# The short convolution on transposed u, with taps as a scale per partition on GpSimd, and the own rows of x copied inside SBUF by transfers

## Chip, cores and metric

The kernel runs on the 8 cores of one Trainium2 chip, one launch. The metric is the device time of the slowest core in microseconds (us). Each core works alone on one chunk of 64 tokens and one half of the MLP's output columns, and streams its own copy of the weights from device memory. All data are float32.

## What is computed

One layer: three mixers beside each other (chunked attention A, differential attention B, short gated convolution C), gated and projected, then an MLP. The change touches C and the residual x.

```python
def _short_gated_conv(bg, cg, xin, conv_w):
    u = cg * xin
    y = lax.conv_general_dilated(u, conv_w[:, None, :], window_strides=(1,), padding=[(2, 0)], ..., feature_group_count=C_WIDTH)
    return bg * y                      # causal, depthwise, width 3

h = _rms(x, norm1_g);  proj = h @ w_in                 # ... bg, cg, xc are columns of proj
gates = sigmoid(h @ w_gate + b_gate)
x = x + (g_a * out_a + g_b * out_b + g_c * out_c) @ w_o
x = x + square(relu(_rms(x, norm2_g) @ w_mlp1)) @ w_mlp2
```

With D = 2048 channels and 3 taps a channel, the convolution itself is small; it needs u at a token and at the two tokens ahead of it, which for a chunk's first two tokens lie in the chunk before (the halo).

## The kernel before

**Weights.** 304 tiles of 128x2048 (1 MiB each) come in one fixed order (`weight_loads`) through a ring `raw` of 8 slots. SyncE issues them; `wait_for_slot` (L309, L307) lets load n go when load n - 8 has been used. TensorE signals the use of a tile with `own_done`.

**Order of the work on TensorE.** Four pairs, each with 16 steps: an own step (`own_step`, L364: the 64 own tokens against 2048 columns, both column halves stacked on partitions 0-63 and 64-127) and a window step (256 tokens, weights split in a high and a low part: ScalarE rounds `w_hi`, L712, VectorE makes `w_lo`, L973; L388 to L390 are the three products). After the second pair comes the stream c_g, after the fourth the streams of `SOLO`: x_c, g_c, v_b, b_g, v_a0, o0, v_a1, o1, then up and down of the MLP. c_g and x_c carry four more matmuls a step for the halo (L377). g_c, b_g, v_a0 and o0 carry rounds of `mix_h` (L484 to L486). v_b is a stream of values (`value_step`, L500).

**Side work.** Small units (`pair_side`, `solo_side`) are put ahead of chosen steps. They write two PSUM banks by turns, in the order of the table `SIDE`; a unit waits until the bank's last content has been read (`before`), and its reader waits for the unit (`full_of`).

In c_g, the units `own_x` (k = 0, 1; L430) bring the 64 own rows of x onto both halves of the partitions by a product with a part of the identity; ScalarE evicts them to `x_own` (L900), and VectorE adds them to o1's result much later.

In v_b stand: six `spread_tap` (k = 0 to 5; L520), which spread a row of taps over the partitions, evicted by ScalarE to `taps` (L933); four `shift` (k = 6 to 9; L534, L536), which move u by one or two tokens with a shift matrix and bring in the halo with `to_front`; four `turn_probs` (k = 10 to 13; L401), each four 128x128 transposes. VectorE multiplies each shifted bank by its taps (`shift_out`, L1121), and GpSimd does the rest:

```python
nc.gpsimd.tensor_tensor(y[:, :], y[:, :], term, ADD).then_inc(conv, 1)
nc.gpsimd.tensor_tensor(term, u[:, :], taps[:, 2, :], MUL).then_inc(conv, 1)
nc.gpsimd.tensor_tensor(y[:, :], y[:, :], term, ADD).then_inc(conv, 1)
```

and later the product with the gate g_c. `values_b` on VectorE waits for these three (`conv`), since `term` and `branch` share memory, and `mix_c` waits for the fourth (`gated_c`).

Of the kernel before, what the change touches and what calls it, by code (L numbers as in the profile page):

```python
# [70 lines left out]
def build_trunk(nc, t):  # L71
# [37 lines left out]
    with ctx:  # L109
# [21 lines left out]
        to_front = sb("to_front", [P, 4, CHUNK + 1])  # L131
# [23 lines left out]
        def columns(array, widths):  # L155
# [3 lines left out]
        ident, gains_norm, gains, pick, lam_cols = columns(first, [P, 2 * KT, 4, 2, 4])  # L159
        norm_g = gains_norm.rearrange("p (i k) -> p i k", i=2)  # L160
        shift1, shift2, half_rows, pair_sum, ones, mask, sub_g = columns(
            consts, [P, P, P, CHUNK, CHUNK, WINDOW, 2 * HD])
# [8 lines left out]
        taps = wide  # L171
        scratch = s[:, :, :].rearrange("p m k -> p (m k)")
        term = branch = qT[:, :, :].rearrange("p m q -> p (m q)")
        gC = q
        x1, hid = spare[:, 0:HALF], spare[:, HALF:D]
        squares, tap_rows = hid, x1
# [27 lines left out]
        gateb_in, taps_in, rel_in = sem("gateb_in"), sem("taps_in"), sem("rel_in")  # L204
# [7 lines left out]
        front_set = sem("front_set")  # L212
# [17 lines left out]
        rel_ready, gated_c = sem("rel_ready"), sem("gated_c")  # L230
# [3 lines left out]
        CONV_STEPS = 3  # L234


        def units(name, n, first=0):
# [64 lines left out]
        def _(sp):  # L302
# [17 lines left out]
            def load_tap_rows():  # L320
                for j in range(3):
                    sp.dma_start(row_pair(tap_rows, j), t["c_conv_w"][j].rearrange("(h n) -> h n", h=2)) \
                        .then_inc(taps_in, 16)
# [13 lines left out]
            for n, at in enumerate(LOADS):  # L337
                if n >= RING:
                    wait_for_slot(n)
                rows, slot, full = weights[n * P:(n + 1) * P, :], raw[:, n % RING, :], raw_full[n % RING]  # L340
                if n < len(LOADS) - 1:
                    sp.dma_start(slot, rows).then_inc(full, 16)
                else:

                    sp.dma_start(slot[:, 0:HALF], rows[:, 0:HALF]).then_inc(full, 16)
                    sp.dma_start(slot[:, HALF:D], rows[:, HALF:D]).then_inc(last_full, 16)
                if at == ("own", 0, 3):
                    sp.dma_start(consts[:, :], t["consts"]).then_inc(consts_in, 16)
                elif at == ("own", 0, 9):
                    load_gate_biases()  # L350
                    load_tap_rows()
                elif at == ("own", 1, 9):
                    load_rel()
# [5 lines left out]
        def _(pe):  # L359
# [64 lines left out]

            def own_x(c):

                pe.wait_ge(*before("own_x", c))
                for h in range(2):
                    col = h * HALF + c * N
                    done = nc.tensor.matmul(bank_of("own_x", c)[h * CHUNK:(h + 1) * CHUNK, :], ident[:, CHUNK:P],  # L430
                                            x[:, NB - 1, col:col + N], start=True, stop=True)
                done.then_inc(full_of("own_x", c)[0], 1)
# [81 lines left out]
            def spread_tap(i):  # L514

                pe.wait_ge(taps_in, 16 * 3)
                pe.wait_ge(*before("taps", i))
                j, c = i // 2, i % 2
                pair = slice(j * ROW_STEP, j * ROW_STEP + 2)
                nc.tensor.matmul(bank_of("taps", i), half_rows[pair, :], tap_rows[pair, c * N:(c + 1) * N], start=True,  # L520
                                 stop=True).then_inc(full_of("taps", i)[0], 1)

            def shift(i):

                if i == 0:
                    pe.wait_ge(*own_acc_read("x_c"))
                    pe.wait_ge(halo_read, 2)
                    pe.wait_ge(front_set, 2)
                pe.wait_ge(*before("shift", i))
                c, back = i % 2, i // 2 + 1  # L530
                o = bank_of("shift", i)
                for h in range(2):
                    rows = slice(h * CHUNK, (h + 1) * CHUNK)
                    nc.tensor.matmul(o[rows, :], (shift1, shift2)[i // 2][:, rows], u[:, c * N:(c + 1) * N],  # L534
                                     start=True, stop=False)
                    done = nc.tensor.matmul(o[rows, :], to_front[:, 2 * h + c, 2 - back:2 - back + CHUNK], uh[:, :],  # L536
                                            start=False, stop=True)
                done.then_inc(full_of("shift", i)[0], 1)
# [165 lines left out]
        def _(act):  # L704
# [156 lines left out]
            for i in range(PAIRS):  # L861
# [34 lines left out]
                if i == AFTER_PAIR:  # L896

                    for c in range(2):
                        act.wait_ge(*full_of("own_x", c))
                        nc.scalar.activation(x_own[:, c * N:(c + 1) * N], bank_of("own_x", c), ACT.Copy) \  # L900
                            .then_inc(read_of("own_x", c)[0], 1)
# [26 lines left out]
            for i in range(6):  # L928
                if i == 0:
                    for j in (2, 3):  # L930
                        act.wait_ge(*read_of("scores_a", j))
                act.wait_ge(*full_of("taps", i))
                nc.scalar.activation(taps[:, i // 2, i % 2 * N:(i % 2 + 1) * N], bank_of("taps", i), ACT.Copy) \  # L933
                    .then_inc(read_of("taps", i)[0], 1)
# [32 lines left out]
        def _(dve):  # L967
# [118 lines left out]
            def values_b():  # L1086
# [3 lines left out]
                dve.wait_ge(conv, CONV_STEPS)  # L1090
# [22 lines left out]
            def shift_out(i):  # L1113
                if i == 0:
                    for j in (4, 5):
                        dve.wait_ge(*read_of("taps", j))
                dve.wait_ge(*full_of("shift", i))
                c = i % 2
                dst, tap = ((y, 1), (term, 0))[i // 2]
                cols = slice(c * N, (c + 1) * N)  # L1120
                nc.vector.tensor_tensor(dst[:, cols], bank_of("shift", i), taps[:, tap, cols], MUL) \  # L1121
                    .then_inc(read_of("shift", i)[0], 1)
# [21 lines left out]
            def mix_c():  # L1144

                dve.wait_ge(*stream_done("b_g"))
                dve.wait_ge(gated_c, 1)
# [85 lines left out]
            for i in range(4):  # L1233
                shift_out(i)
            for i in range(4):
                probs_low("pT_a", i)

# [14 lines left out]
            for c in range(2):  # L1252
                dve.wait_ge(*read_of("own_x", c))
# [27 lines left out]
        def _(pool):  # L1281
# [3 lines left out]
            nc.gpsimd.memset(to_front[:, :, :], 0.0).then_inc(front_set, 1)  # L1285
            pool.wait_ge(front_set, 1)
            pool.wait_ge(first_in, 16)
            nc.gpsimd.tensor_copy(to_front[:, :, 0:2], ident.rearrange("p (j c) -> p j c", j=4)[:, :, HALO - 2:HALO]) \
                .then_inc(front_set, 1)

# [4 lines left out]
            def convolve():  # L1295

                for i in (2, 3):
                    pool.wait_ge(*read_of("shift", i))
                nc.gpsimd.tensor_tensor(y[:, :], y[:, :], term, ADD).then_inc(conv, 1)
                pool.wait_ge(conv, 1)  # L1300
                nc.gpsimd.tensor_tensor(term, u[:, :], taps[:, 2, :], MUL).then_inc(conv, 1)
                pool.wait_ge(conv, 2)
                nc.gpsimd.tensor_tensor(y[:, :], y[:, :], term, ADD).then_inc(conv, 1)
# [13 lines left out]
            pool.wait_ge(conv, CONV_STEPS)  # L1317
            pool.wait_ge(gate_done, 3)
            nc.gpsimd.tensor_tensor(y[:, :], y[:, :], gC[:, :], MUL).then_inc(gated_c, 1)
# [3 lines left out]
def first_columns(norm_gains, gains, lam, part):  # L1323

    pick = np.repeat(np.eye(2, dtype=np.float32)[part:part + 1], P, 0)
    return np.concatenate([np.eye(P, dtype=np.float32), norm_gains, gains, pick, lam], 1)


def constants(mask, sub_g):
# [3 lines left out]
    same_half = i[:, None] // CHUNK == i[None, :] // CHUNK  # L1333
    shift1 = np.eye(P, k=1) * same_half
    shift2 = np.eye(P, k=2) * same_half
# [4 lines left out]
    parts = [shift1, shift2, half_rows, pair_sum, np.ones((P, CHUNK))]  # L1340
# [93 lines left out]
```

## Time and profile before

| what | value |
|---|---|
| median of 3 runs | 1007.17 us (1007.06 to 1009.99) |
| the profiled execution's own time | 1004.95 us |
| its span on core 0, the slowest | 1003.4 us |
| spans of the 8 cores | 997.3 to 1003.4 us |
| moved by DMA on core 0 | 323.57 MB, mean 322 GB/s |

A profile shows one execution. Busy times say how much an engine did, not what it held up: for that one asks what each engine waited for, and in which stretch of the span. Here the stretches differ much, so views by window are used: time runs from the span's start, and c_g begins at 186 us, g_c at 461, v_b at 516, b_g at 560.7, v_a0 at 616, o0 at about 644 and o1 at about 690 us.

### The profile page before, as it was taken

What the parts mean: (1) busy time and instruction counts of PE and PEld (TensorE: products, weight loads), DVE (VectorE), ACT (ScalarE), POOL (GpSimd) and SP (SyncE); (2) the same over time, 40 slices, a digit from 0 to 9 for tenths busy, and PEclk for the clock granted to TensorE, in tenths of its full rate; (3) what the DMA queues carried; (4) which work ended last, traced back from release to release, by engine and by line L of the source; (5) the groups of instructions that cost most, each with busy time, mean ns of one, the idle gap of its engine ahead of it and who ended that gap; (6) DMA issues with size and microseconds to landing.
All of it is one profiled execution on the core that took longest, in us unless ns stands there. A gap on an engine that the chain in (4) does not pass through costs nothing.

```text
span 1003.4 us, 11180 instructions; the slowest of 8 cores (997.3 to 1003.4 us)
## 1 busy us (share of the span) xinstructions
PE 892.4 (89%) x4332; PEld 409.1 (41%) x4332; DVE 160.2 (16%) x210; ACT 202.7 (20%) x448; POOL 32.0 (3%) x21
## 2 busy tenths in 40 slices
PE   3999999999999999899999999998877787666666
PEld 1555555323555555223446546655322222121121
DVE  2332322103322222203011302100100000000000
ACT  2242542321524522612120110100000000000000
POOL 0000100110000100100001200000000000000000
PEclk9999999999999999999999999999888888999999
DMA  8999999999999989989999999999999999999997
GB/s 255 344 346 333 341 297 337 342 335 312 309 321 330 318 287 311 302 256 314 314 295 324 336 346 341 305 299 336 338 351 334 341 345 347 336 344 346 335 342 252
DMA packets 46571, 323.57 MB, mean 322 GB/s; under 512 B 5036, under 2 KB 6188, under 8 KB 7736
## 3 DMA queue, kind: packets, MB, share of 16 engines
q1 hardware_dynamic: 46520, 322.86, 96.0%
q8 instruction: 36, 0.59, 0.2%
q14 instruction: 15, 0.12, 0.0%
HBM read 322.57 MB, written 0.26 MB: 322 GB/s over the span
## 4 chain that ended last, share of the span: by engine, by line
PE 69%; DMA 28%; ACT 1%; issue 1%; DVE 0%; SPq 0%; DVEq 0%; ACTq 0%
DMA raw<-weights_dram 28%; PE acc_own L364 21%; PE acc_win L364 8%; PE acc_win L388 7%; PE acc_win L389 6%; PE acc_win L390 6%; PE acc_win L500 4%; PE side L484 3%; PE acc_win L377 3%; PE side L485 2%; PE side L486 2%; PE side L401 2%; PE acc_own L500 1%; PE side L458 1%; PE side L511 1%; PE side L520 1%
## 5 line engine op out<-in xcount | busy, mean ns | idle before, releaser
L364 PE MATMUL acc_own<-raw,own_h 128*64 128x512 f32 x896 | 219.5, 611 | 7.0 <-DMA raw<-weights_dram 5.5
L364 PE MATMUL acc_win<-raw,kT 128*64 128x512 f32 x512 | 136.7, 658 | 51.6 <-DMA raw<-weights_dram 51.0
L973 DVE TENSOR_TENSOR w_lo<-raw,w_hi 128x1024 fp32r<-128x1024 f32 x64 | 78.2, 1225 | 223.9 <-ACT w_hi L712 223.9
L388 PE MATMUL acc_win<-w_hi,hT_hi 128*128 128x512 f32 x256 | 108.8, 425 | 2.9 <-DVE w_lo L973 2.9
L712 ACT ACTIVATE w_hi<-raw 128x1024 fp32r<-128x1024 f32 x64 | 67.2, 1054 | 195.1 <-PE acc_win L390 150.1
L364 PEld LDWEIGHTS acc_own<-raw,own_h 128*64 128x64 f32 x896 | 56.2, 138 | 114.1 <-issue 112.8
L389 PE MATMUL acc_win<-w_hi,hT_lo 128*128 128x512 f32 x256 | 102.1, 399 | 0.0
L390 PE MATMUL acc_win<-w_lo,hT_hi 128*128 128x512 f32 x256 | 101.1, 395 | 0.0
L364 PEld LDWEIGHTS acc_win<-raw,kT 128*64 128x64 f32 x512 | 38.4, 145 | 143.7 <-issue 143.6
L364 PE MATMUL acc_own<-raw,kT 128*64 128x512 f32 x256 | 68.3, 655 | 29.3 <-DMA raw<-weights_dram 29.2
L388 PEld LDWEIGHTS acc_win<-w_hi,hT_hi 128*128 128x128 f32 x256 | 48.5, 189 | 64.8 <-issue 55.7
L364 PE MATMUL acc_win<-raw,own_h 128*64 128x512 f32 x256 | 63.7, 630 | 1.9 <-ACT own_h L804 1.9
L390 PEld LDWEIGHTS acc_win<-w_lo,hT_hi 128*128 128x128 f32 x256 | 48.7, 190 | 11.7
L389 PEld LDWEIGHTS acc_win<-w_hi,hT_lo 128*128 128x128 f32 x256 | 48.7, 190 | 8.3
L364 PEld LDWEIGHTS acc_own<-raw,kT 128*64 128x64 f32 x256 | 19.3, 144 | 76.7 <-issue 76.7
L1278 DVE TENSOR_TENSOR kT<-acc_win,kT 128x512 f32<-128x512 f32 x1 | 0.7, 692 | 282.0 <-PE acc_win L364 282.0
L484 PE MATMUL side<-w_hi,hT_hi 128*128 128x512 f32 x96 | 42.7, 445 | 0.0
L485 PE MATMUL side<-w_hi,hT_lo 128*128 128x512 f32 x96 | 38.1, 396 | 0.0
L486 PE MATMUL side<-w_lo,hT_hi 128*128 128x512 f32 x96 | 37.5, 390 | 0.0
L377 PE MATMUL acc_win<-raw,own_h 128*32 128x512 f32 x256 | 34.1, 605 | 0.0
L484 PEld LDWEIGHTS side<-w_hi,hT_hi 128*128 128x128 f32 x96 | 17.9, 187 | 35.7 <-issue 33.3
L364 PEld LDWEIGHTS acc_win<-raw,own_h 128*64 128x64 f32 x256 | 18.1, 141 | 34.5 <-issue 34.5
(142 smaller groups left out, 521.9 us busy)
## 6 DMA issues: line engine op xcount, KB each, us to landing
raw<-weights_dram SPq DMA_DIRECT2D x303, 1024.0 KB, 13.4
x<-xw_dram SPq DMA_DIRECT2D x4, 512.0 KB, 9.1
wide<-rel_ext_dram SPq DMA_DIRECT2D x2, 512.0 KB, 16.0
raw<-weights_dram SPq DMA_DIRECT2D x2, 512.0 KB, 21.2
consts<-consts_dram SPq DMA_DIRECT2D x1, 512.0 KB, 24.1
out_dram<-kT SPq DMA_DIRECT2D x1, 256.0 KB, 2.0
first<-first_dram SPq DMA_DIRECT2D x1, 85.0 KB, 2.0
wide<-b_gate_dram SPq DMA_DIRECT2D x3, 8.0 KB
```

Source lines behind the costliest of these rows:

```text
L364: done = nc.tensor.matmul(acc[h * CHUNK:(h + 1) * CHUNK, c * N:(c + 1) * N], stationary, moving[:, (h * cols + c) * N:(h * cols + c + 1) * N],
L377: done = nc.tensor.matmul(acc_halo[name][j * HALO:(j + 1) * HALO, :], own_h[:, k, 0:HALO], moving[:, j * N:(j + 1) * N], start=(k == 0), s ...
L388: nc.tensor.matmul(o, hT_hi[:, k, tokens], w_hi[:, r, cols], start=(k == 0), stop=False)
L389: nc.tensor.matmul(o, hT_lo[:, k, tokens], w_hi[:, r, cols], start=False, stop=False)
L390: done = nc.tensor.matmul(o, hT_hi[:, k, tokens], w_lo[:, r, cols], start=False, stop=(k == KT - 1))
L401: done = nc.tensor.transpose(o[:, j * P:(j + 1) * P], src, ident)
L484: nc.tensor.matmul(o, h_hi[:, b, tile], pT_hi[:, heads, b, :], start=(b == 0), stop=False)
L485: nc.tensor.matmul(o, h_lo[:, b, tile], pT_hi[:, heads, b, :], start=False, stop=False)
L486: done = nc.tensor.matmul(o, h_hi[:, b, tile], pT_lo[:, heads, b, :], start=False, stop=(b == NB - 1))
L500: done = nc.tensor.matmul(acc[h * CHUNK:(h + 1) * CHUNK, m * width:(m + 1) * width], mixed(k)[:, (2 * m + h) * CHUNK:(2 * m + h + 1) * CHU ...
L712: nc.scalar.activation(w_hi[:, n % SPLIT, :], raw[:, slot_of("keys", i, k // 2), (k % 2) * HALF:(k % 2 + 1) * HALF], ACT.Copy).then_inc(sp ...
L973: nc.vector.tensor_tensor(w_lo[:, n % SPLIT, :], raw[:, slot_of("keys", i, k // 2), (k % 2) * HALF:(k % 2 + 1) * HALF], w_hi[:, n % SPLIT, ...
```

## The change

The halves of u are turned on TensorE (`turn_conv_input`, two units; `turn_halo`, one), so that channels lie on partitions and tokens along the row; ScalarE copies them to `uT`, rows of 2 + 64 tokens, with the halo's last two tokens in front. A shift in time is then an offset in the row, and a tap is a scale per partition and group of 64 elements, which stands in `first`. GpSimd makes the three products and two sums into `convT`, and two units (`turn_conv`) turn the result back, at k = 12 and 13 of v_b; VectorE multiplies them by the gate into `y` (`conv_out`). Tap rows, shift matrices and `to_front` go. `turn_probs("a")` moves from k = 10 to 13 to k = 4 to 7. `own_x` goes: SyncE issues two transfers from `x` to `x_own` after load ("own", 0, 9).

```diff
-                + units("own_x", 2) + units("kT", 4, 4 * KEYS_B1) + units("scores_b", 4)
+                + units("kT", 4, 4 * KEYS_B1) + units("scores_b", 4)
...
-                + units("y_b", KT) + units("taps", 6) + units("shift", 4) + units("pT_a", 4) + units("y_a0", KT)
+                + units("y_b", KT) + units("uT", 2) + units("uhT", 1) + units("pT_a", 4) + units("convT", 2)
+                + units("y_a0", KT)
...
-            def load_tap_rows():
...
+            def copy_own_x():
+                for i in range(4):
+                    sp.wait_ge(x_in[i], 16)
+                for h in range(2):
+                    sp.dma_start(x_own[h * CHUNK:(h + 1) * CHUNK, :], x[CHUNK:P, NB - 1, h * HALF:(h + 1) * HALF]) \
+                        .then_inc(x_own_in, 16)
...
+            def turn_conv_input(i):
+                if i == 0:
+                    pe.wait_ge(*own_acc_read("x_c"))
+                turn_own("uT", i, u)
+            def turn_halo():
+                pe.wait_ge(halo_read, 2)
+                turn("uhT", 0, [uh[:, c * P:(c + 1) * P] for c in range(4)])
+            def turn_conv(i):
+                if i == 0:
+                    pe.wait_ge(conv, CONV_STEPS)
+                turn("convT", i, [convT[:, m, :, :].rearrange("p h c -> p (h c)") for m in range(4 * i, 4 * i + 4)])
...
                 if name == BETWEEN:
-                    if k < 2:
-                        own_x(k)
-                    elif 8 <= k < 12:
+                    if 8 <= k < 12:
                         turn_keys(KEYS_B1, k - 8)
...
                 elif name == "v_b":
-                    if k < 6:
-                        spread_tap(k)
-                    elif k < 10:
-                        shift(k - 6)
-                    elif k < 14:
-                        turn_probs("a", k - 10)
+                    if k < 2:
+                        turn_conv_input(k)
+                    elif k == 2:
+                        turn_halo()
+                    elif 4 <= k < 8:
+                        turn_probs("a", k - 4)
+                    elif k in (12, 13):
+                        turn_conv(k - 12)
...
+            for i in range(2):
+                turned_out("uT", i, uT[:, 4 * i:4 * i + 4, :, 2:2 + CHUNK])
+            act.wait_ge(*full_of("uhT", 0))
+            rows = bank_of("uhT", 0).rearrange("p (q j r) -> p j q r", q=4, j=4)
+            for h in range(2):
+                done = nc.scalar.activation(uT[:, :, h, 0:2].rearrange("p (j q) c -> p j q c", j=2),
+                                            rows[:, 2 * h:2 * h + 2, :, HALO - 2:HALO], ACT.Copy)
...
+            def conv_out(i):
+                dve.wait_ge(*full_of("convT", i))
+                dve.wait_ge(gate_done, 3)
+                cols = slice(i * N, (i + 1) * N)
+                nc.vector.tensor_tensor(y[:, cols], bank_of("convT", i), gC[:, cols], MUL) \
+                    .then_inc(read_of("convT", i)[0], 1)
...
             for i in range(4):
-                shift_out(i)
-            for i in range(4):
                 probs_low("pT_a", i)
+            for i in range(2):
+                conv_out(i)
...
+                def tapped(dst, back):
+                    scale = tap[:, 2 - back, :, :].unsqueeze(3).to_broadcast([P, MH, 2, CHUNK])
+                    return nc.gpsimd.tensor_tensor(dst, uT[:, :, :, 2 - back:2 - back + CHUNK], scale, MUL)
+
+                tapped(convT, 0).then_inc(conv, 1)
+                for back in (1, 2):
+                    if back == 2:
+                        pool.wait_ge(conv, 3)
+                    tapped(termT, back).then_inc(conv, 1)
+                    pool.wait_ge(conv, 2 * back)
+                    nc.gpsimd.tensor_tensor(convT, convT, termT, ADD).then_inc(conv, 1)
```

TensorE's order in v_b before, from its first step: L520 are the tap units, L534 and L536 the shift units, L500 the steps.

```order
L520 MATMUL side<-spare,consts 128x512
L500 MATMUL acc_win<-raw,x 64x256 x8
L520 MATMUL side<-spare,consts 128x512
L500 MATMUL acc_win<-raw,x 64x256 x8
...
L534 MATMUL side<-u,consts 64x512
L536 MATMUL side<-uh,to_front 64x512
L534 MATMUL side<-u,consts 64x512
L536 MATMUL side<-uh,to_front 64x512
L500 MATMUL acc_win<-raw,x 64x256 x8
```

The same place after the change; L403 are groups of four turned tiles, L493 the steps, and x16, x32 are two and four steps with nothing between them.

```order
L403 MATMUL side<-first,u 128x128 x4
L493 MATMUL acc_win<-raw,x 64x256 x8
L403 MATMUL side<-first,u 128x128 x4
L493 MATMUL acc_win<-raw,x 64x256 x8
L403 MATMUL side<-first,uh 128x128 x4
L493 MATMUL acc_win<-raw,x 64x256 x16
...
L493 MATMUL acc_win<-raw,kT 64x256 x32
L403 MATMUL side<-first,wide 128x128 x4
L493 MATMUL acc_win<-raw,kT 64x256 x8
L403 MATMUL side<-first,wide 128x128 x4
L493 MATMUL acc_win<-raw,kT 64x256 x24
```

Ten units ahead of the steps have become five, and the last two stand behind GpSimd's work.

GpSimd's order from the last reciprocal roots of the attention on, before (L1319 is the product with the gate):

```order
L1293 TENSOR_TENSOR r_k<-ms_k,neg_half 128x16
L1299 TENSOR_TENSOR keys<-keys,qT 128x1024
L1301 TENSOR_TENSOR qT<-u,wide 128x1024
L1303 TENSOR_TENSOR keys<-keys,qT 128x1024
L1293 TENSOR_TENSOR r_b<-ms_b,neg_half 128x4
L1319 TENSOR_TENSOR keys<-keys,q 128x1024
```

and after (L1274 are products with a tap, L1282 sums):

```order
L1263 TENSOR_TENSOR r_k<-ms_k,neg_half 128x16
L1274 TENSOR_TENSOR wide<-uT,first 128x1024 x2
L1282 TENSOR_TENSOR wide<-wide 128x1024
L1274 TENSOR_TENSOR wide<-uT,first 128x1024
L1282 TENSOR_TENSOR wide<-wide 128x1024
L1263 TENSOR_TENSOR r_b<-ms_b,neg_half 128x4
```

Four large operations have become five, all ahead of r_b and of TensorE's two result units.

## Rows read from the trace of the kernel before

**Rows 1.** The page, busy time by engine: us, share of the span, instructions.

```profile
PE 892.4 (89%) x4332; PEld 409.1 (41%) x4332; DVE 160.2 (16%) x210; ACT 202.7 (20%) x448; POOL 32.0 (3%) x21
```

**Rows 2.** TensorE's waits, 28 to 690 us: total, times, longest; first and last entry.

```profile
PE side L401 <- ACT keys L784: 2.7, 1, 2.7
...
PE acc_win L388 <- DVE w_lo L973: 0.9, 1, 0.9
```

**Rows 3.** TensorE's waits, 690 to 1003 us.

```profile
PE acc_win L364 <- DMA raw<-weights_dram: 51.0, 52, 2.0
PE acc_own L364 <- DMA raw<-weights_dram: 29.2, 30, 1.7
```

**Rows 4.** Stretches: us, busy PE, PEld, DVE, ACT, POOL; PEclk, DMA share, GB/s.

```profile
461.00:516.00 55.00, 55.00 (x224) 24.34 (x220) 7.76 (x11) 10.71 (x25) 0.00 (x0) 1.00 0.95 309
516.00:560.70 44.70, 44.70 (x319) 25.58 (x320) 7.47 (x10) 8.10 (x12) 7.08 (x3) 1.00 0.98 318
560.70:616.00 55.30, 55.30 (x228) 24.50 (x224) 10.01 (x16) 7.42 (x16) 3.37 (x2) 1.00 1.00 345
616.00:646.00 30.00, 29.06 (x317) 23.54 (x316) 7.99 (x12) 3.35 (x5) 0.00 (x0) 1.00 0.99 331
646.00:673.90 27.90, 27.90 (x144) 13.83 (x144) 3.01 (x4) 2.75 (x4) 0.00 (x0) 1.00 0.87 282
...
720.00:980.00 260.00, 186.06 (x709) 53.59 (x704) 0.00 (x0) 9.23 (x12) 0.00 (x0) 0.90 1.00 342
```

**Rows 5.** DMA issues, 461 to 516 us: KB each, median us to landing.

```profile
raw<-weights_dram SPq DMA_DIRECT2D x17, 1024.0 KB, 6.8
```

**Rows 6.** DMA issues, 646 to 673 us.

```profile
raw<-weights_dram SPq DMA_DIRECT2D x8, 1024.0 KB, 5.8
```

**Rows 7.** TensorE in order of time, start of c_g: start us, us, what.

```profile
186.12 1.08 PE L430 MATMUL side<-x,first 128*64 128x512 f32 x4
...
193.56 1.94 PE L364 MATMUL acc_own<-raw,own_h 128*64 128x512 f32 x8
...
196.42 1.08 PE L364 MATMUL acc_own<-raw,own_h 128*64 128x512 f32 x4
```

**Rows 8.** TensorE in order of time, v_b: first units of each kind, last steps.

```profile
516.06 1.12 PE L520 MATMUL side<-spare,consts 2*128 2x512 f32 x2
...
533.53 1.08 PE L534 MATMUL side<-u,consts 128*64 128x512 f32 x4
...
547.46 0.66 PE L401 MATMUL side<-first,s 128*128 128x128 f32 x4
...
555.43 5.40 PE L500 MATMUL acc_win<-raw,kT 128*64 128x256 f32 x48
...
560.66 1.89 PE L364 MATMUL acc_own<-raw,own_h 128*64 128x512 f32 x8
```

**Rows 9.** GpSimd in order of time: the masked sum, the convolution.

```profile
199.78 4.55 POOL L1313 TENSOR_TENSOR wide<-wide,consts 128x2048 f32<-128x2048 f32 x1
...
546.74 2.36 POOL L1299 TENSOR_TENSOR keys<-keys,qT 128x1024 f32<-128x1024 f32 x1 [134.55 <-DVE qT L1121]
549.24 2.36 POOL L1301 TENSOR_TENSOR qT<-u,wide 128x1024 f32<-128x1024 f32 x1
```

**Rows 10.** ScalarE in order of time, v_b: sigmoid, one eviction of a bank.

```profile
519.56 1.06 ACT L845 ACTIVATE q<-q 128x1024 f32<-128x1024 f32 x1
...
523.14 0.60 ACT L933 ACTIVATE wide<-side 128x512 f32<-128x512 f32 x1 [1.55 <-PE side L520]
```

**Rows 11.** First pair in order of time: rounding, rest, and first product of one tile.

```profile
69.57 1.06 ACT L712 ACTIVATE w_hi<-raw 128x1024 fp32r<-128x1024 f32 x1 [3.82 <-DMA raw<-weights_dram]
...
70.80 1.22 DVE L973 TENSOR_TENSOR w_lo<-raw,w_hi 128x1024 fp32r<-128x1024 f32 x1 [3.14 <-ACT w_hi L712]
...
76.25 0.50 PE L388 MATMUL acc_win<-w_hi,hT_hi 128*128 128x512 f32 x1
```

**Rows 12.** The page, DMA issues: the store of the result.

```profile
out_dram<-kT SPq DMA_DIRECT2D x1, 256.0 KB, 2.0
```

More of the change, by code:

```diff
@@ L130, in build_trunk @@
         uh = sb("uh", [P, N])
-        to_front = sb("to_front", [P, 4, CHUNK + 1])
+        uT = sb("uT", [P, MH, 2, 2 + CHUNK])
         q = sb("q", [P, HALF])
@@ L157, in columns @@
             return [array[:, end - width:end] for width, end in zip(widths, ends)]
-        ident, gains_norm, gains, pick, lam_cols = columns(first, [P, 2 * KT, 4, 2, 4])
+        ident, gains_norm, gains, pick, lam_cols, tap_cols = columns(first, [P, 2 * KT, 4, 2, 4, 3 * KT])
+        tap = tap_cols.rearrange("p (j m h) -> p j m h", j=3, h=2)
         norm_g = gains_norm.rearrange("p (i k) -> p i k", i=2)
-        shift1, shift2, half_rows, pair_sum, ones, mask, sub_g = columns(
-            consts, [P, P, P, CHUNK, CHUNK, WINDOW, 2 * HD])
+        half_rows, pair_sum, ones, mask, sub_g = columns(consts, [P, CHUNK, CHUNK, WINDOW, 2 * HD])
         own_T = own_h[:, :, HALO:]
@@ L170, in build_trunk @@
         bias_rows = wide[:, 2, :]
-        taps = wide
+        convT, termT = (wide[:, i, :].rearrange("p (m h c) -> p m h c", m=MH, h=2) for i in range(2))
         scratch = s[:, :, :].rearrange("p m k -> p (m k)")
-        term = branch = qT[:, :, :].rearrange("p m q -> p (m q)")
+        branch = qT[:, :, :].rearrange("p m q -> p (m q)")
         gC = q
         x1, hid = spare[:, 0:HALF], spare[:, HALF:D]
-        squares, tap_rows = hid, x1
+        squares = hid
         tail = kT[:, :, :].rearrange("p m k -> p (m k)")
@@ L229, in build_trunk @@
         conv = sem("conv")
-        rel_ready, gated_c = sem("rel_ready"), sem("gated_c")
+        rel_ready = sem("rel_ready")
         mix_part, mix_done = sem("mix_part"), sem("mix_done")
@@ L233, in build_trunk @@
         hid_done, result_done = sem("hid_done"), sem("result_done")
-        CONV_STEPS = 3
+        CONV_STEPS = 5
         def units(name, n, first=0):
@@ L350, in _ @@
                     load_gate_biases()
-                    load_tap_rows()
+                    copy_own_x()
                 elif at == ("own", 1, 9):
@@ L423, in own_rows @@
                 done.then_inc(full_of("rx", 0)[0], 1)
[L425 to L432, printed above, removed]
             def turn_keys(pair, i):
@@ L512, in bias @@
                                  stop=True).then_inc(full_of(name, c)[0], 1)
[L514 to L523, printed above, removed]
+            def turn_conv_input(i):
                 if i == 0:
                     pe.wait_ge(*own_acc_read("x_c"))
[L527 to L538, printed above, removed]
+                turn_own("uT", i, u)
[6 more added lines that the diff above has]
+                turn("convT", i, [convT[:, m, :, :].rearrange("p h c -> p (h c)") for m in range(4 * i, 4 * i + 4)])
             def pair_side(i, k):
@@ L896, in _ @@
                 if i == AFTER_PAIR:
[L898 to L901, printed above, removed]
                     key_squares(KEYS_B1)
@@ L927, in _ @@
             gate("g_c", gC)
[L928 to L934, printed above, removed]
+            for i in range(2):
[5 more added lines that the diff above has]
+                                            rows[:, 2 * h:2 * h + 2, :, HALO - 2:HALO], ACT.Copy)
+            done.then_inc(read_of("uhT", 0)[0], 1)
             for i in range(4):
@@ L1111, in x_conv_out @@
                                                op0=MUL, op1=MUL).then_inc(halo_read, 1)
[L1113 to L1122, printed above, removed]
+            def conv_out(i):
[4 more added lines that the diff above has]
+                    .then_inc(read_of("convT", i)[0], 1)
             def values_a(r):
@@ L1233, in _ @@
             for i in range(4):
-                shift_out(i)
-            for i in range(4):
                 probs_low("pT_a", i)
+            for i in range(2):
+                conv_out(i)
             values_b()
@@ L1249, in _ @@
             values_a(1)
-            for c in range(2):
-                dve.wait_ge(*read_of("own_x", c))
+            dve.wait_ge(x_own_in, 32)
             dve.wait_ge(*stream_done("o1"))
@@ L1283, in _ @@
             pool.wait_ge(half_set, 1)
[L1285 to L1289, printed above, removed]
             def rsqrt(dst, src, n, wait, count, done):
@@ L1297, in convolve @@
                 for i in (2, 3):
[L1298 to L1303, printed above, removed]
+                    pool.wait_ge(*read_of("scores_a", i))
+                for name, i in (("uT", 0), ("uT", 1), ("uhT", 0)):
+                    pool.wait_ge(*read_of(name, i))
+                def tapped(dst, back):
[8 more added lines that the diff above has]
+                    nc.gpsimd.tensor_tensor(convT, convT, termT, ADD).then_inc(conv, 1)
             rsqrt(r_x, ms_x, NB, msx_done, 1, rx_done)
@@ L1316, in _, with first_columns @@
             rsqrt(r_b, ms_b, BH, msb_done, 1, rb_done)
-            pool.wait_ge(conv, CONV_STEPS)
-            pool.wait_ge(gate_done, 3)
-            nc.gpsimd.tensor_tensor(y[:, :], y[:, :], gC[:, :], MUL).then_inc(gated_c, 1)
             rsqrt(r_1, ms_1, 1, *read_of("ss1", 0), r1_done)
-def first_columns(norm_gains, gains, lam, part):
+def first_columns(norm_gains, gains, lam, taps, part):
     pick = np.repeat(np.eye(2, dtype=np.float32)[part:part + 1], P, 0)
-    return np.concatenate([np.eye(P, dtype=np.float32), norm_gains, gains, pick, lam], 1)
+    return np.concatenate([np.eye(P, dtype=np.float32), norm_gains, gains, pick, lam, taps], 1)
 def constants(mask, sub_g):
     i = np.arange(P)
-    same_half = i[:, None] // CHUNK == i[None, :] // CHUNK
-    shift1 = np.eye(P, k=1) * same_half
-    shift2 = np.eye(P, k=2) * same_half
     half_rows = np.zeros((P, P))
@@ L1339, in constants @@
     pair_sum = i[:, None] % CHUNK == np.arange(CHUNK)[None, :]
-    parts = [shift1, shift2, half_rows, pair_sum, np.ones((P, CHUNK))]
+    parts = [half_rows, pair_sum, np.ones((P, CHUNK))]
     return np.concatenate([p.astype(np.float32) for p in parts] + [np.repeat(v, P, 0) for v in (mask, sub_g)], 1)
@@ L1393 @@
     shared = {
[L1394 removed]
+        "b_gate": np.asarray(b_gate),
         "rel_ext": np.pad(rel, ((0, 0), (0, 3 * P - rel.shape[1])), mode="edge"),
@@ L1420 @@
             "weights": weights[part],
-            "first": first_columns(norm_gains, gains, lam, part),
+            "first": first_columns(norm_gains, gains, lam, taps, part),
             "consts": constants(np.where(key + (chunk + 1) * CHUNK < WINDOW, NEG, 0.0).astype(np.float32),
```

11 lines of the change are left out of this document (3 added, 8 removed).

## The prediction, made blind

> **What bounds the kernel now.** The first view is the busy time by engine [rows 1]: TensorE is busy 892.4 of 1003.4 us, so an instruction taken from it may be worth its time. Whether it is depends on the stretch, so the second view is TensorE's own waits. From 28 to 690 us the longest is 2.7 us, behind ScalarE, and the list of that stretch (five entries, 8.6 us together) has no transfer in it [rows 2]. From 690 us on, 80.2 us are waited for weights, in 82 pieces [rows 3]. So the kernel has two parts: TensorE paces the first, transfers the second. The table of stretches says the same from the other side [rows 4]: PE busy is 44.70 of 44.70 us in stream v_b and 55.30 of 55.30 in b_g, while from 720 to 980 us PE is busy 186 of 260 us and the DMA engines run at share 1.00 and 342 GB/s. That rate is what this core gets when its queue is never empty: a load of 1.049 MB each 3.07 us.
>
> Since a load may be issued only when TensorE has used the load eight places earlier, time saved on TensorE in the first part issues later loads earlier. It reaches the end of the kernel only where transfers had idle time to give up, because the last part runs at the transfers' rate whatever TensorE does. The question is how much idle time lies between the saving and 674 us. In g_c, just before v_b, a load lands 6.8 us (median) after its issue [rows 5]; at 646 to 673 us it is 5.8 us, at 282 GB/s and share 0.87 [rows 4, 6]. In both places the queue is nearly empty.
>
> **own_x.** In stream c_g the first two steps carry own_x and take (193.56 - 186.12) / 2 = 3.72 us; the next, without it, 196.42 - 193.56 = 2.86 us [rows 7]. Two units go: 2 x 0.86 = 1.7 us. The stretch to 516 us has idle transfer time to give (309 GB/s in g_c against 342, rows 4), so all of it passes on. ScalarE's two evictions of 128x512 leave an engine that nobody waits for here: nothing.
>
> **The units beside v_b.** Its 16 steps run from 516.06 to 560.66 us [rows 8]. The last three after the last turned unit take 560.66 - 555.43 = 5.23 us, 1.74 us each: the bare step. Six steps with tap units take 17.47 us, so the units cost 17.47 - 6 x 1.74 = 7.0 us. Four steps with shift units take 13.93 us: 7.0 us. From 547.46 to 555.43 lie three bare steps and four groups of four turned 128x128 tiles: (7.97 - 5.22) / 4 = 0.69 us a group. The change removes 14.0 us and adds five such groups (two of u, one of the halo, two of the result), 5 x 0.69 = 3.4 us. **TensorE's net: 10.5 us here, 12.2 us with own_x.** v_b would take 34 us in place of 44.6.
>
> **What of the 10.5 us the transfers can follow.** From 516 to 673.9 us they move 44.7 x 318 + 55.3 x 345 + 30 x 331 + 27.9 x 282 = 51.1 MB [rows 4]. At 342 GB/s that takes 149.4 of the 157.9 us: 8.5 us can be given up, no more. By the 345 GB/s of b_g, the best row, it would be 9.8 us; by the 331 of 616 to 646 us, where the queue is also never short, 3.5 us. I take 8.5, since 342 is a mean over 260 us with a full queue. The sum is **8.5 + 1.7 = 10.2 us**, with ends 12.2 (TensorE's whole saving) and 3.5 + 1.7 = 5.2.
> The Trainium skill (DMA: Bandwidth & Descriptors, Where 436 GB/s comes from) puts the limit of the memory side near 358 GB/s per core. By that figure the 51.1 MB would take 142.7 us, 15.2 us would be free, and the whole 12.2 us would arrive; the rows never show more than 345 GB/s over such a stretch, so I stay below it.
>
> **Does TensorE run dry?** Before v_b a slot is used again every 3.44 us (16 steps in 55 us), so a load is issued 8 x 3.44 = 27.5 us ahead of the end of its own use and lands after 6.8: about 21 us of cover. In the new v_b 16 steps take 34 us, their replacements 16 x 3.07 = 49 us: the cover falls by 15 us to 6, of which a step needs 2. It holds, narrowly, and b_g (3.46 us a step) builds it up again. Should TensorE wait a little, nothing is added, for then transfers already set the end.
>
> **GpSimd.** Three operations of 128x1024 and the product with the gate go; five of 128x1024 come, ahead of both result units, for which TensorE now waits at step 12. Now one takes 2.36 us, starts 2.50 us apart [rows 9]. The new ones read a scale repeated over 64 elements and rows of 64 with a gap: unmeasured. From below, the masked sum with a repeated operand does 2048 elements in 4.55 us [rows 9], 2.28 us per 1024; from above I allow double, 4.55 us each. I take 2.5 us: it is two inputs in float32 as in both rows. ScalarE must first finish the sigmoid (until 520.6 us, 4.6 us into v_b), copy two banks at 0.6 us [rows 10] and the halo's columns in two small pieces: GpSimd starts some 6.5 us into the stream and is done at 6.5 + 12.5 = 19 us. TensorE reaches step 12 after 12 x 1.74 + 7 x 0.69 = 25.7 us: 6.7 us of cover. That cover ends at 3.8 us an operation. The halo unit at step 2 comes 4.9 us into v_b and needs the bank that ScalarE frees at 5.2: a wait of about 0.4 us, within what the transfers can't follow anyway. VectorE's four shift products become two products with the gate, after step 13 and before the sums of v_b: hidden. GpSimd's product with the gate leaves the path to mix_c, on which nobody waited.
>
> **The copies of x.** Two transfers of 0.262 MB join SyncE's queue behind the gate biases; three small tap loads leave, the constants shrink by 0.131 MB, the first load grows by 0.025. In a full queue the copies cost 0.524 / 342 = 1.5 us; above, twice the 2.0 us in which the store of 256 KB lands [rows 12], 4.0 us. Net 1.1 to 3.6 us later for each load behind them. SyncE's waits for x are long met. Who waits? At 69.57 us ScalarE starts to round a tile it had waited for, VectorE follows it by some 2.5 us, and TensorE uses it at 76.25 [rows 11]: 4.2 us of cover. The delay fits, and the queue catches up in the window pairs, where TensorE needs 3.2 us a load. **Nothing.** The zeroing and copy of to_front on GpSimd at the very start go; nobody waited for them.
>
> **The sum.** The profiled execution took 1004.95 us, span 1003.4. Less 10.2: 994.8. The median of the three runs is 1007.17, 2.2 above the profiled one, so the forecast for the median is **997.0 us**, 1.0% faster.
>
> **Rivals.**
> A, all of TensorE's saving arrives: the transfers run a little above 342 GB/s between 516 and 674 us. For it, 345 in b_g. Against, a single stretch. 1007.2 - 12.2 = 995.0 us.
> B, the transfers give less: with a full queue on every core from 516 us on, the rate is 331. For it, that row has a full queue too. Against, the 260 us at 342, when all cores stream. 1007.2 - 5.2 = 1002.0 us.
> C, GpSimd becomes the bound of v_b. At 4.55 us (starts 4.7 apart) the chain ends at 30.0 us, TensorE waits 4.3, and 12.2 - 4.3 = 7.9 us are left: 999.3 us. It turns to the other side when an operation takes (25.7 - 6.5 + 12.2) / 5 = 6.3 us: from there TensorE loses more at step 12 than it saved. At 7.2 us it is 5 x 7.2 + 6.5 - 25.7 - 12.2 = 4.6 us slower, 1011.8. For it, only that this pattern has no row; against, it needs 2.7 times the measured duration.
> D, the bytes set the time throughout. Then 0.42 MB more at the mean 322 GB/s add 1.3 us: 1008.5, no change. For it, a DMA share of 0.87 to 1.00 in every stretch. Against, landings of 5.8 us, where eight queued loads at 3.07 us each would take over 20, and no wait for weights before 690 us.
>
> **How the numbers follow.** Forecast 0.62, A 0.14, B 0.13, C hidden-bound 0.04, C slower 0.02, D 0.05. Runs of before differ by 2.9 us, and 0.3% (3.0 us) is about what a measurement of this kernel can tell from no change. Faster by more than that: the first three and C's mild form, 0.93. Same: most of D, 0.04. Slower: C's hard form and a remainder, 0.03. The range goes from 993 (A, with a run as far below the median as the profiled one) to 1003.5 (B and half a run's spread).
>
> **What would show it.** Right: v_b in 33 to 36 us; c_g's steps all 2.86; a result unit in step 12 without a wait; landings at 646 to 673 us of 8 us or more in place of 5.8, at 335 GB/s or more; the waits for weights as long in the last part as now, only starting some 10 us earlier. Wrong: a wait of PE behind GpSimd at step 12 (C), a wait of PE for weights in v_b or b_g of more than 2 us with a rate below 335 (B), a landing still near 5.8 at 646 to 673 us (A).

## The result: 0.5% faster, half of what was forecast

The changed kernel takes 1003.4 us (median of 6 runs, 1002.17 the fastest), the kernel before beside it 1008.28 us. Two of these six runs, and one of the six of the kernel before, were slow ones of 1103 to 1119 us, in which some cores had a lower granted clock; without them the ratio is 0.9949, 95% interval 0.9933 to 0.9965: 5.1 us of 1007, where 10.2 were forecast. Timed a second time, it is 0.9950 (0.9934 to 0.9966). The profiled execution of the changed kernel has its slowest span on core 2, 1000.6 us.

The page of the changed kernel, busy time by engine, against [rows 1]:

```profile
PE 879.6 (88%) x4300; PEld 402.4 (40%) x4300; DVE 156.7 (16%) x208; ACT 199.3 (20%) x444; POOL 33.4 (3%) x20
```

TensorE is busy 12.8 us less. Its order of time through v_b, against [rows 8]:

```profile
513.20 0.60 PE L403 MATMUL side<-first,u 128*128 128x128 f32 x4
...
518.47 0.63 PE L403 MATMUL side<-first,uh 128*128 128x128 f32 x4 [0.34 <-ACT uT L788]
...
532.39 7.08 PE L493 MATMUL acc_win<-raw,kT 128*64 128x256 f32 x64
539.40 0.66 PE L403 MATMUL side<-first,wide 128*128 128x128 f32 x4
...
547.12 1.95 PE L493 MATMUL acc_win<-raw,kT 128*64 128x256 f32 x16 [1.00 <-DMA raw<-weights_dram]
549.23 1.94 PE L366 MATMUL acc_own<-raw,own_h 128*64 128x512 f32 x8 [0.15 <-DMA raw<-weights_dram]
```

v_b now lasts from 513.2 to 549.1 us, 35.9 in place of 44.6. TensorE waits 0.3 us in it for the bank that ScalarE frees (0.4 was forecast) and 1.2 us for weights, 1.0 in it and 0.15 right behind it. The result unit at 539.40 has no wait. GpSimd is done long before it, against [rows 9]:

```profile
519.60 3.77 POOL L1274 TENSOR_TENSOR wide<-uT,first 128x1024 f32<-128x1024 f32 x2 [110.18 <-ACT uT L913]
523.51 2.36 POOL L1282 TENSOR_TENSOR wide<-wide 128x1024 f32<-128x1024 f32 x1
526.02 1.91 POOL L1274 TENSOR_TENSOR wide<-uT,first 128x1024 f32<-128x1024 f32 x1
528.07 2.37 POOL L1282 TENSOR_TENSOR wide<-wide 128x1024 f32<-128x1024 f32 x1
```

The chain ends at 530.44 us, 9.0 us ahead. So TensorE did what was forecast. What followed is in the table of stretches (columns as in [rows 4]; the first row is v_b, then b_g, v_a0, and the stretch in which TensorE paced the loads before):

```profile
513.20:549.10 35.90, 34.53 (x293) 21.40 (x291) 6.09 (x8) 5.97 (x10) 10.41 (x5) 1.00 0.95 317
549.10:604.00 54.90, 54.77 (x222) 24.44 (x223) 8.13 (x16) 7.43 (x16) 1.02 (x1) 1.00 1.00 341
604.00:634.00 30.00, 29.06 (x317) 23.75 (x317) 7.99 (x12) 3.35 (x5) 0.00 (x0) 1.00 1.00 326
634.00:662.00 28.00, 28.00 (x136) 13.35 (x134) 3.00 (x4) 2.75 (x4) 0.00 (x0) 1.00 1.00 343
...
720.00:980.00 260.00, 182.35 (x700) 52.77 (x698) 0.00 (x0) 9.23 (x12) 0.00 (x0) 0.91 1.00 340
```

The light stretch is gone: 343 GB/s at share 1.00 in place of 282 at 0.87, and a load issued there lands 14.2 us later (median), against 5.8 [rows 6]:

```profile
raw<-weights_dram SPq DMA_DIRECT2D x8, 1024.0 KB, 14.2
```

TensorE now has idle time there that shows nowhere as a wait, since it lives from loads already landed; the wait comes later. From 690 us on, against [rows 3]:

```profile
PE acc_win L366 <- DMA raw<-weights_dram: 58.9, 59, 1.8
PE acc_own L366 <- DMA raw<-weights_dram: 29.4, 31, 1.6
```

88.3 us in place of 80.2: on these two cores 8 us of what TensorE saved went into waiting for weights. Both had a granted clock of 0.90 and 0.91 from 720 to 980 us. In the later profiles, with 0.97 to 1.00 there, the same waits are 99.3 us before (mean of the cores of three profiles) and 103.6 after (two profiles): 4.3 us more. So the size depends on the clock, as a slower TensorE waits less between the same loads; that the waits grew does not.

### The profile page after: what moved, and what is told of

It is laid out like the page before. It is cut to its first block, busy times and chain, and to the rows that moved or that the text cites. A ratio compares the mean times of both kernels' runs of the same rounds, so it can differ in the third digit from the quotient of the medians.

```text
span 1000.6 us, 11089 instructions; the slowest of 8 cores (994.7 to 1000.6 us)
## 1 busy us (share of the span) xinstructions
PE 879.6 (88%) x4300; PEld 402.4 (40%) x4300; DVE 156.7 (16%) x208; ACT 199.3 (20%) x444; POOL 33.4 (3%) x20
## 4 chain that ended last, share of the span: by engine, by line
PE 65%; DMA 32%; ACT 1%; issue 1%; SPq 1%; DVE 0%; ACTq 0%; DVEq 0%
DMA raw<-weights_dram 32%; PE acc_own L366 21%; PE acc_win L390 7%; PE acc_win L366 7%; PE acc_win L391 6%; PE acc_win L392 6%; PE acc_win L379 3%; PE side L477 3%; PE acc_win L493 3%; PE side L478 2%; PE side L479 2%; PE side L403 2%; PE acc_own L493 1%; PE side L451 1%; PE side L504 1%
```

## The experiments

The loads can be followed one by one by their landing events in the trace. This table (worked out from those, mean of the 8 cores; us) is used below. The expectations number their theories; theory 1, on which the argument rests, is that from v_b to o1 the transfers now set the pace, and that this is what clips the saving. "Used" is when v_a1's last load, the 200th, has been used; then the landing of the 201st and of the 303rd load, and the pace between these two; last the timed ratio to the kernel before.

```
kernel                     used   201st   303rd   us/load  ratio (95%)
before, 4 profiles        683.9   678.3   992.8   3.084
changed, 3 profiles       673.2   671.7   988.6   3.107    0.9949 (0.9933-0.9965)
copies alone              683.4   677.7   993.2   3.092    1.0006 (0.9996-1.0016)
convolution alone         674.9   672.5   987.7   3.090    0.9945 (0.9932-0.9959)
3 extra steps in v_b      677.6   671.8   987.9   3.099    0.9937 (0.9925-0.9950)
6 extra steps in v_b      683.0   677.5   993.1   3.094    0.9989 (0.9980-0.9998)
3 extra steps in g_c      678.7   677.4   994.4   3.108    1.0007 (0.9990-1.0024)
copies issued late        673.2   670.8   987.8   3.108    0.9956 (0.9941-0.9972)
tap rows still loaded     674.0   671.2   986.5   3.091    0.9949 (0.9934-0.9963)
GpSimd 3 products more    673.1   671.0   987.6   3.103    0.9940 (0.9926-0.9953)
two biases by transfers   665.2   663.2   978.8   3.094    0.9870 (0.9856-0.9883)
```

**The same two kernels again.** No edit.

> The kernel before, profiled a second time, to see how far the pace of the loads differs between two profiles of one kernel. Theory 1 (the transfers' full-queue pace between v_b and o1 is what clips the saving): the pace from the 201st to the 303rd load is again 3.07 to 3.09 us a load (mean of the cores), since it belongs to the kernel. Theory 2 (the pace is a matter of the execution; the profiled run of before was a quick one by 2 to 3 us): it is 3.10 to 3.12 here, as in the changed kernel, and the run takes 1007 us or more.

> The changed kernel, profiled and timed again. Theory 1: ratio 0.995 again, pace of the last part 3.11 us a load, TensorE's last step of v_a1 again some 11 to 12 us earlier than in the kernel before while the next load lands only 4 to 7 us earlier. Theory 2: the pace lies anywhere from 3.07 to 3.12, and the gain differs with it by 3 us.

The kernel before came again at 3.078 us a load over the last part (3.077 in its first profile), the changed one at 3.100 (3.114). TensorE had used the 200th load 11 us earlier, the 201st landed 7.6 us earlier, the 303rd 5.3. The first half of theory 1 holds; that the quick pace was one quick execution does not, so far.

**Each half alone.** For the copies, own_x's units and evictions go and `copy_own_x` comes; for the convolution, all the rest of the change.

```diff
-                + units("own_x", 2) + units("kT", 4, 4 * KEYS_B1) + units("scores_b", 4)
+                + units("kT", 4, 4 * KEYS_B1) + units("scores_b", 4)
...
                     load_tap_rows()
+                    copy_own_x()
```

> Only own_x is replaced by the two transfers; the convolution is that of before, the tap rows are loaded as before. Theory 1: 1.7 us of TensorE's time lies ahead of 516 us, where the queue is nearly empty, so all of it arrives: 1.5 to 2 us faster, ratio 0.998. Theory 3 (the copies delay the loads behind them and cost what own_x saved): 0 or slower.

> Only the convolution is changed; own_x stays on TensorE. Theory 1: TensorE saves 10.5 us in v_b, the transfers follow with 3 to 4 us: ratio 0.996 to 0.997. Theory 3: the copies were what spoilt the gain, and without them 8 us or more arrive: ratio below 0.992.

The copies alone gain nothing: 1.0006, within 0.1% of no change. Theory 1 missed here. In this kernel loads land 18 to 20 us after their issue where the copies are issued, near 45 us, and TensorE in the first pairs has little cover; its waits from 28 to 690 us on the slowest core begin with this row:

```profile
PE acc_win L396 <- DVE w_lo L966: 5.0, 4, 2.0
```

`w_lo` is late because, as I read it, its tile landed late. Before, this entry is 0.9 us [rows 2]; it differs from core to core (1.4 to 5.0 us on four cores with the copies alone, 0.9 to 2.8 in the changed kernel's second profile). The mean of the cores is the better witness: TensorE ends the second pair at 181.5 us before, at 182.6 with the copies alone and at 181.6 in the changed kernel, and it ends c_g 0.7 us and 1.6 us earlier than before. So the copies cost 1 us where they stand alone. That they do not in the changed kernel, which has 0.13 MB less of constants and no tap rows in that queue, is measured; that those are the reason is not tested. The convolution alone gives 0.9945, as much as both: not the 3 to 4 us of theory 1, not the 8 of theory 3, but 5.5.

**Work put back onto TensorE.** Three extra own steps, 5.2 us, into v_b, or into g_c just ahead of it:

```diff
+                    if name == "v_b" and k in (8, 9, 10):
+                        own_step(acc_own, own_T[:, k, :], raw[:, slot_of("solo", name, k), :], True, True)
```

> The changed kernel with 3 extra own steps on TensorE in v_b (k = 8 to 10, into a bank that nobody reads before it is cleared): 3 x 1.74 = 5.2 us of useless work. Theory 1 (from v_b to o1 the transfers now set the pace; at the end of v_a1 a load lands 10 to 12 us after its issue where 5.5 would be the least, so TensorE has 5 to 6 us to spare): the end stays within 1 us of the changed kernel, ratio 0.995. Rival (TensorE still sets the pace there): 5.2 us slower than the changed kernel, ratio 1.000.

> The same 5.2 us of extra steps, put into g_c just ahead of v_b. Theory 1: here TensorE sets the pace and the queue is nearly empty, so all 5.2 us arrive: ratio 1.000. Theory 4 (the bytes and the pace of the transfers set the whole time, wherever TensorE saves or loses): no change, ratio 0.995.

This is the plainest pair of the study. In v_b the 5.2 us cost nothing that can be measured (0.9937, the changed kernel 0.9949); 16 steps earlier the same work costs 5.8 us (1.0007). The 201st load lands at 671.8 us with the extra work in v_b and at 677.4 with it in g_c. Ahead of v_b TensorE sets the pace, from v_b on the transfers do. With six steps:

> The changed kernel with 6 extra own steps in v_b (k = 6 to 11), 10.4 us, about what the change saved there. Theory 1: 5 to 6 us are hidden as with three steps, the rest pushes TensorE back into the lead: 4 to 5 us slower than the changed kernel, ratio 0.999. On the pace of the last part: theory 6 (the 3.08 us a load of before follow from the lighter traffic at 646 to 673 us, when each core waits for TensorE) expects 3.08 us again here, since that light stretch returns; without such a link it stays at 3.10.

0.9989: 4.0 us slower than the changed kernel. TensorE is back in the lead, loads land 6.9 us after issue in this stretch, and the pace of the last part is 3.094 in this one profile, not the 3.08 that theory 6 expected of the light stretch.

**The ring without the work.** Only the loads and four matmuls on each.

> Leaves out the whole computation but for one own step per load (four matmuls on each of the 304 tiles, one accumulated tile is stored): the ring is full all the time on all cores. Theory 1 (the pace of a full queue is a property of the 8 cores together, 3.08 to 3.13 us a load whenever all are full): span of 304 x 3.08 to 3.13 = 936 to 952 us plus 15. Theory 5 (the pace of the last part depends on how much was moved before it, which would explain why it fell from 3.08 to 3.10 and 3.11 us in the changed kernel): the pace grows along the run, above 3.13 us in its second half.

Its two stretches on the slowest core, DMA share and GB/s last:

```profile
100.00:500.00 400.00, 251.25 (x1032) 74.37 (x1032) 0.00 (x0) 0.00 (x0) 1.00 1.00 341
500.00:940.00 440.00, 274.61 (x1123) 81.62 (x1125) 0.00 (x0) 0.00 (x0) 0.99 1.00 339
```

The span is 963.7 us, and the mean pace of the cores 3.10, 3.10, 3.11, 3.11, 3.09 and 3.08 us a load over six stretches of some 50 loads. It does not grow, so theory 5 falls. A queue that is full on all cores takes 3.10 us in the mean, not the 3.07 that I read from one core of one execution. Over the 102 loads of the table it takes 3.085, as in the kernel before. And some 964 us is what no TensorE saving can pass while these bytes stay.

**The copies later.** `copy_own_x` behind load (own, 3, 3).

```diff
-                    copy_own_x()
                 elif at == ("own", 1, 9):
                     load_rel()
+                elif at == ("own", 3, 3):
+                    copy_own_x()
```

> The changed kernel with the two copies of x issued behind load (own, 3, 3), near 315 us, where loads land 8 us after their issue, instead of behind (own, 0, 9), where the queue is full. Theory 1: the copies delayed TensorE by 1.3 us in the second pair (its last step there ends at 182.6 us in the kernel with the copies alone, 181.7 before), which own_x's 1.7 us only just paid for; now this is saved: 1 to 1.5 us faster than the changed kernel, ratio 0.9935 to 0.994. Rival (the copies cost nothing early): ratio 0.995.

0.9956: no gain. In the changed kernel the early copies cost nothing that can be measured.

**The place of the weights in memory**, with the tap rows declared and loaded as before, unused:

> The changed kernel, with the tap rows still declared and loaded (three loads of 8 KB that nobody uses), so that the weights lie at the same place in device memory as before the change. Theory 7 (the pace fell because the weights moved in device memory when the tap rows went): the pace from the 201st to the 303rd load is 3.08 again and the kernel 2 us faster than the changed one, ratio 0.993. Else: 3.10, ratio 0.995.

0.9949, where the layout as the cause called for 0.993. The pace, 3.091, lies between the two readings (3.08 and 3.10), so the time speaks against the layout and the pace does not settle it.

**GpSimd longer:**

> The changed kernel with three of GpSimd's tap products made once more ahead of the chain (8 operations of 128x1024 in place of 5), some 6 us. In the profile the chain ended 9 us before TensorE's first result unit: no change, ratio 0.995, and the result unit still does not wait. Rival C of the prediction (GpSimd bounds v_b) would show 3 us or more.

0.9940, and the chain still ends at 538.1 us for a result unit at 540.7 on the profiled core. Even with three operations more, GpSimd does not bound v_b (rival C).

**Less work ahead of v_b.** If the reading of the extra steps is right, TensorE's time is worth its full price ahead of v_b. There four bias units stood.

```diff
+            def spread_bias(g, dst, done):
+                for h in range(2):
+                    sp.dma_start(dst[h * CHUNK:(h + 1) * CHUNK, :],
+                                 bass.AP(t["b_gate"].tensor, g * D + h * HALF, [[0, CHUNK], [1, HALF]])) \
+                        .then_inc(done, 16)
...
+                elif at == ("own", 2, 12):
+                    spread_bias(0, gA, gate_a_in)
+                elif at == ("solo", "x_c", 5):
+                    sp.wait_ge(*read_of("qT_a", 1))
+                    sp.wait_ge(*read_of("qT_a", 0))
+                    sp.wait_ge(ssq_done, 2)
+                    spread_bias(2, gC, gate_c_in)
```

> The changed kernel with four more side units off TensorE, all ahead of v_b: the biases of the gates g_a and g_c, so far spread over the partitions by matmuls (1.05 us each, pair 4 and x_c), come by four transfers that read one row 64 times (1.05 MB, 3.3 us of a full queue, issued near 290 and 390 us, where loads land 8 us after issue). Theory 1: 4.2 us saved where TensorE sets the pace, all of which arrives: ratio 0.991. Theory 4 (bytes and pace set the time): 3.3 us slower than the changed kernel, ratio 0.998.

0.9870, 13.1 us faster than the kernel before and 8 faster than the changed one: right in direction, and twice the size. By the same events as in the table, TensorE is 8.0 us ahead of the changed kernel already when the 120th load has been used. 4.2 us are the units. Most of the rest is a wait that they had caused: the changed kernel's longest entries from 28 to 690 us (its second profile)

```profile
PE acc_win L390 <- DVE w_lo L954: 2.8, 3, 1.2
PE side L403 <- ACT keys L768: 2.7, 1, 2.7
PE side L403 <- DVE keys L1118: 2.6, 1, 2.6
```

and those of this kernel:

```profile
PE side L417 <- DVE keys L1131: 2.6, 1, 2.6
PE acc_win L380 <- DMA raw<-weights_dram: 2.3, 2, 1.3
...
PE acc_win L404 <- DVE w_lo L964: 0.9, 1, 0.9
```

ScalarE used to evict two bias units in x_c ahead of the key normalisation. In order of time, the second of them and the normalisation in the changed kernel's second profile, then the normalisation in this kernel:

```profile
418.74 0.60 ACT L821 ACTIVATE q<-side 128x512 f32<-128x512 f32 x1 [6.03 <-PE side L504]
419.24 4.76 ACT L768 ACTIVATE keys<-keys,r_k 128x128 f32<-128x128 f32 x16
```

```profile
407.72 4.77 ACT L780 ACTIVATE keys<-keys,r_k 128x128 f32<-128x128 f32 x16
```

ScalarE had stood idle for 6.03 us until TensorE put out the unit; without it the keys are done 11.5 us earlier and TensorE no longer waits 2.7 us for them. 4.2 and 2.7 make 6.9 of the 8.0 us; the rest is not told apart, as the `w_lo` entry differs from core to core. This is the version that beats both.

**Is the pace of the last part the kernel's?** Three more profiles.

> The kernel before, third profile. If the pace of the last 102 loads belongs to the kernel: 3.075 to 3.08 us a load as in its two other profiles. If it scatters between executions by 0.01 us or so: 3.085 or more in this or the next profile.

> The kernel before, fourth profile, with the same two readings as for the third: 3.075 to 3.08 us a load if the pace is the kernel's own, 3.085 or more if it scatters.

> The changed kernel, third profile: 3.10 to 3.11 us a load if the pace belongs to the kernel; 3.09 or less here would make it scatter. At the 201st load it is again 7 us ahead of the kernel before.

The kernel before came at 3.089 and 3.090, the changed one at 3.108. So the pace scatters by 0.01 us a load between executions, and 3.077 was the low end; but four of before (3.077 to 3.090) stay below three of the changed one (3.100 to 3.114). The means differ by 0.023 us, 2.4 us over 102 loads. The other kernels, one profile each, narrow this: where TensorE leads as before (copies alone, six extra steps) it is 3.092 and 3.094, and the four relatives of the changed kernel that differ from it by a useless addition or a moved copy (three steps in v_b, late copies, tap rows, longer GpSimd) have 3.091 to 3.108; the convolution alone has 3.090. The two groups overlap, so a difference is likely and its size is not fixed.

## Where the prediction held and where it failed

- *TensorE's saving, 12.2 us:* it arrived. TensorE has used the 200th load 10.7 us earlier, which is 12.2 less the 0.3 for the bank and 1.2 for weights in and behind v_b.
- *own_x, all of 1.7 us passes on:* TensorE ends c_g 1.6 us earlier, but at the end nothing of it can be told: the two halves together do not beat the convolution alone, and alone 1.1 of the 1.7 us are eaten before c_g, where TensorE ends the second pair that much later.
- *What the transfers can follow, 8.5 us:* **this is the term that failed.** It took 342 GB/s, the mean of one core over 260 us, for the whole way from 516 to 673.9 us. The three profiles of the changed kernel show 335, 338 and 339 GB/s there, mean of the cores. Two stretches lie below 342. In the first 14 us of v_b the queue only fills: 301 to 312 GB/s at a DMA share of 0.93 to 0.96. In v_a0 (604 to 634 us) it is 329 to 331 at share 1.00, and 338 with the stream alone; the prediction had this row, 331 [rows 4], and counted it as time that could be given up. Against 342 the two cost 1.5 and 1.0 us; b_g, at 342 to 346, gives some back. By the term's own formula 51.1 MB then leave 5.4 to 7.2 us. Measured: the 201st load landed 6.6 us earlier (5.2 to 7.5) where the forecast needed 10.2; 1.5 us of this were there before v_b, so the term was 5.1 us and not 8.5. Behind it, over the last 102 loads, which I took as unchanged, the profiles show 2.4 us more lost. 6.6 - 2.4 = 4.2 us by the profiles; the timed runs give 5.1. So 3.4 us of the miss are this term, and the rest is the last part's pace, as far as it is the kernel's.
- *TensorE does not run dry:* nearly; it waited 1.2 us for weights. The three extra steps, four times as much, cost nothing, so neither does this.
- *GpSimd, the halo unit, VectorE:* hidden, as said. GpSimd's 2.5 us an operation was on the safe side.
- *The signs for being right:* nearly all came, with half the time: v_b in 35.9 us, c_g's first steps 2.87, a result unit without a wait, landings at 14.2 us and 343 GB/s. None of them measures how far the transfers followed. One that does, the waits for weights in the last part "as long as now", failed: they grew by 4 to 8 us. B's sign (more than 2 us of waits in v_b or b_g, a rate below 335) did not come, although B's price did.
- *The copies, nothing:* right for the changed kernel, wrong by 1 us for the copies alone.
- *Rivals:* B, the transfers give less, is what happened. That its price fits, 5.1 us for 5.2, is luck: it reckoned with 331 GB/s all the way and an unchanged last part, and came to the same by 335 to 339 and a slower last part. I gave it 0.13 because one core's long mean seemed the better witness than the rows with a full queue on TensorE's side of the kernel. D is refuted by the extra steps and by the biases: bytes do not set the time ahead of v_b. The rule of the Trainium skill (DMA: Bandwidth & Descriptors, Where 436 GB/s comes from), some 358 GB/s a core, was not reached: the most that a core shows over b_g is 348 GB/s (changed kernel, second profile). By that rule all 12.2 us would have come.

What stays open: why the last part, the same loads under the same code, goes at 3.107 us a load in the changed kernel and at 3.084 before. The bytes moved before are excluded, since the pace of the stream alone does not grow. The layout and the light stretch are not: restoring either brought one profile of 3.091 and one of 3.094, between the two. The phase of the cores to each other was not tried. Open is also why v_a0 moves 329 to 331 GB/s at share 1.00.

## What to carry over

A saving on an engine is worth its price only up to the slack of the next resource between the saving and the end; work that slack out in bytes and in a rate that was measured with the queue full on all cores, and take the low end of it. To learn which resource sets a stretch, put the same useless work on each side of the supposed border: 5.2 us cost nothing in v_b and 5.8 us in g_c, and that told where the next saving had to be made. Write down a sign that measures the term itself (here how much earlier the last load ahead of the border lands), and not only signs that it is there. A small unit can cost more than its own time where another engine must evict it ahead of something late.

## What the runs showed of the hardware

- A GpSimd product of 128x1024 float32 with a scale repeated over 64 elements took 1.91 us (3.77 for two), the sum of two full operands 2.36; the product of two full operands in the kernel before took 2.36 as well [rows 9].
- With 8 cores loading at once and nothing else to do, a core gets 339 to 341 GB/s (the slowest), and a load of 1 MiB comes each 3.08 to 3.11 us (mean of the cores, stretches of some 50 loads), steady over 950 us.
- In the last part, where transfers set the pace, cores 0 to 5 of the kernel before's first profile had a granted clock of 0.89 to 0.90 and waited 77 us for weights, cores 6 and 7 had 1.00 and waited 99 us; their spans lie in the same range (997 to 1003 us).
- Four transfers that read one row of 4 KB 64 times each did no visible harm between full loads: the second pair landed 8.2 us after issue, among loads that took 11.2.
